# Expert numbers ahead of the places, gathers one step ahead, grouped turnings and scatterings, second places on GpSimd

### What is the reference?

```python
def moe_swiglu(h, w_router, w_gate, w_up, w_down):
    logits = jnp.einsum('bld,de->ble', h, w_router).astype(jnp.float32)
    top_val, top_idx = lax.top_k(logits, TOP_K)
    gate = jax.nn.softmax(top_val, axis=-1)
    combine = jnp.einsum('blk,blke->ble', gate, jax.nn.one_hot(top_idx, N_EXPERTS, dtype=jnp.float32)).astype(h.dtype)
    out = jnp.zeros_like(h)
    for e in range(N_EXPERTS):
        act = jax.nn.silu(h @ w_gate[e]) * (h @ w_up[e])
        out = out + combine[..., e:e + 1] * (act @ w_down[e])
    return out
```

### What does the change do?

DVE works out the expert numbers before the places and no longer builds the places of the second half: GpSimd does, with two comparisons and an addition for each of three token tiles, and signals `place_second`. TensorE and ScalarE read the expert numbers before the gathers, and TensorE runs 4 warming products before them. Gathers of the second half run one step ahead of the block that uses them. Both turnings of a chunk follow one block, the six scatterings of a quarter run in two groups of three, and the last scattering stands ahead of all norm parts.

```diff
@@ -260,7 +260,7 @@
         ml_den, ml_rows, ml_back = sem("ml_den"), sem("ml_rows"), sem("ml_back")
         LOGITS, LOGITS_TURNED, TURNED, POSITIONS = 1, 2, (3, 4, 6), 5
         ROUNDED, LOGIT_ROWS, TOK_HIGH, EXPONENTS = 1, 2, (3, 4, 6), 5
-        SELECTED, REDUCED, TOK_LOW, EXPERT_IDS, WEIGHTS = 1, 2, (3, 4, 5), 6, 7
+        SELECTED, REDUCED, TOK_LOW, EXPERT_IDS, WEIGHTS = 1, 2, (3, 5, 6), 4, 7
         gu_silu, gu_full, gu_high, gu_low, down_free = (sem(n) for n in (
             "gu_silu", "gu_full", "gu_high", "gu_low", "down_free"))
         place, slots_in, back = (sem(n) for n in ("place", "slots_in", "back"))
@@ -270,6 +270,7 @@
         turned_in = [sem("turned_in0"), sem("turned_in1")]
         y_out = sem("y_out")
         spread_dve, spread_act = ml_state, ssd_state
+        goals, place_second, GOALS0, PLACE_SECOND0 = ret_h, ml_h, DEPTH * RH, DEPTH * NH
         SPREAD_DVE0, SPREAD_ACT0 = DEPTH * NH, DEPTH * SP
 
         def values_of(l, g):
@@ -428,6 +429,8 @@
         steps_all, gt, eq = temp(272, 64), temp(336, 192), temp(528, 192)
         is_past, eid_f, of_place, slot_info = temp(720, 128), kept(54, OVER), kept(72, QUADS * NE), kept(120, N_INFO * QUADS)
         of_unit, place_weight = kept(176, QUADS * NE), kept(224, QUADS)
+
+        second_place = temp(1024, HALF)
 
         def token_part(n):
 
@@ -1283,7 +1286,7 @@
                 def gather(half, k):
 
                     if k == 0:
-                        pe.wait_ge(place, half + 1)
+                        pe.wait_ge(*((place, 1) if half == 0 else (place_second, PLACE_SECOND0 + 1)))
                     n = half * KT + k
                     b = (6, 7, 4, 5)[n % 4]
                     take_bank(b, gx_in, n + 1)
@@ -1363,31 +1366,33 @@
                             if u == QUADS - 1:
                                 ins.then_inc(m_scat, 1)
 
+                pe.wait_ge(rt_dve, EXPERT_IDS)
+                expert_of = [pe.value_load(eid[0:1, u:u + 1], min_val=0, max_val=NE - 1) for u in range(QUADS)]
+                warm(7, 4)
                 for k in range(KT):
                     gather(0, k)
-                pe.wait_ge(rt_dve, EXPERT_IDS)
-                expert_of = [pe.value_load(eid[0:1, u:u + 1], min_val=0, max_val=NE - 1) for u in range(QUADS)]
+                gather(1, 0)
                 for c_ in range(CHUNKS):
                     for k in range(KT):
-                        if c_ == 0:
-                            gather(1, k)
+                        if c_ == 0 and k + 1 < KT:
+                            gather(1, k + 1)
                         gate_up(c_, k)
                         if c_ == 0 and k == KT - 1:
                             slot_sums()
-                        if c_ and k in (3, 4):
-                            turn_half(c_ - 1, k - 3)
+                        if c_ and k == 4:
+                            for half in range(2):
+                                turn_half(c_ - 1, half)
                 for q_ in range(QUARTERS):
                     for f in range(F_TILES):
                         down(q_, f)
-                        if q_ == 0 and f in (3, 4):
-                            turn_half(CHUNKS - 1, f - 3)
-                        if q_ and 3 <= f < 3 + QUADS:
-                            scatter(q_ - 1, (f - 3,))
+                        if q_ == 0 and f == 4:
+                            for half in range(2):
+                                turn_half(CHUNKS - 1, half)
+                        if q_ and f in (5, 8):
+                            scatter(q_ - 1, range(f - 5, f - 2))
+                scatter(QUARTERS - 1, range(QUADS))
                 pe.wait_ge(m_add, KT - 3)
-                for j in range(4):
-                    norm_part((l + 1) * NORMS, j, last_sq)
-                scatter(QUARTERS - 1, range(QUADS))
-                for j in range(4, KT):
+                for j in range(KT):
                     norm_part((l + 1) * NORMS, j, last_sq)
 
 
@@ -1863,14 +1868,14 @@
                     act.wait_ge(m_add, j + 1)
                     act.activation(tile(last_sq, j), tile(xT, j), ACT.Square).then_inc(sq_ready, 1)
 
+                act.wait_ge(rt_dve, EXPERT_IDS)
+                expert_of = [act.value_load(eid[0:1, u:u + 1], min_val=0, max_val=NE - 1) for u in ACT_SPREAD]
                 for k in range(KT):
                     gathered(0, k)
-                act.wait_ge(rt_dve, EXPERT_IDS)
-                expert_of = [act.value_load(eid[0:1, u:u + 1], min_val=0, max_val=NE - 1) for u in ACT_SPREAD]
-                spread_weights(0)
                 for k in range(KT):
                     gathered(1, k)
-                    spread_weights(k + 1)
+                    spread_weights(k)
+                spread_weights(KT)
                 for c_ in range(1, CHUNKS):
                     for k in range(KT):
                         spread_weights(c_ * KT + k + 1)
@@ -2399,6 +2404,12 @@
                 st(dve.tensor_tensor(steps_all.rearrange("p (e j) -> p e j", e=NE), step.unsqueeze(1).to_broadcast(all8), counts.unsqueeze(2).to_broadcast(all8), ALU.is_lt))
                 st(dve.tensor_reduce(n_over, steps_all.rearrange("p (e j) -> p e j", e=NE), AX.X, ALU.add))
                 st(dve.tensor_tensor_scan(over_end, ones[:, 0:NE], n_over, 0.0, ALU.mult, ALU.add))
+                past3 = is_past.rearrange("p (i e) -> p i e", i=OVER)
+                over4 = [P, OVER, NE]
+                st(dve.tensor_tensor(past3, over_end.unsqueeze(1).to_broadcast(over4), mc[:, M_OVER:M_OVER + OVER].unsqueeze(2).to_broadcast(over4), ALU.is_le))
+                st(dve.tensor_reduce(eid_f, past3, AX.X, ALU.add))
+                st(dve.tensor_scalar(eid_f, eid_f, NE - 1.0, None, ALU.min))
+                dve.tensor_copy(eid[:, :], eid_f[0:1, :]).then_inc(rt_dve, 1)
                 st(dve.tensor_tensor(over_at, over_end, n_over, ALU.subtract))
                 st(dve.scalar_tensor_tensor(out=rest, in0=over_at, scalar=float(UNIT), in1=mc[:, M_REST:M_REST + NE], op0=ALU.mult, op1=ALU.add))
                 dve.scalar_tensor_tensor(out=off3, in0=pos3, scalar=UNIT - 0.5, in1=rest.unsqueeze(1).to_broadcast([P, 3, NE]), op0=ALU.is_gt, op1=ALU.mult)
@@ -2412,6 +2423,8 @@
                 dve.tensor_copy(goal3[0:NB, :, 2], chosen3[0:NB, :, 2])
                 st(dve.tensor_copy(goal3[32:32 + NB, :, 2], chosen3[0:NB, :, 2]))
 
+                dve.sem_inc(goals, 1)
+
                 def places_of(half):
 
                     a, z = half * HALF, (half + 1) * HALF
@@ -2424,13 +2437,6 @@
                 places_of(0)
                 token_low(1)
                 token_low(2)
-                past3 = is_past.rearrange("p (i e) -> p i e", i=OVER)
-                over4 = [P, OVER, NE]
-                st(dve.tensor_tensor(past3, over_end.unsqueeze(1).to_broadcast(over4), mc[:, M_OVER:M_OVER + OVER].unsqueeze(2).to_broadcast(over4), ALU.is_le))
-                st(dve.tensor_reduce(eid_f, past3, AX.X, ALU.add))
-                st(dve.tensor_scalar(eid_f, eid_f, NE - 1.0, None, ALU.min))
-                dve.tensor_copy(eid[:, :], eid_f[0:1, :]).then_inc(rt_dve, 1)
-                places_of(1)
                 moe_first, moe_used = r.at, tuple(r.used)
 
                 def spread_weights(n):
@@ -2654,6 +2660,13 @@
                     add_squares((l + 1) * NORMS, hT)
                     continue
 
+                pool.wait_ge(goals, GOALS0 + 1)
+                for tt in range(3):
+                    a, z = HALF, 2 * HALF
+                    st(pool.tensor_scalar(place_part(tt)[:, a:z], place_row[:, a:z], goal[:, tt:tt + 1], None, ALU.is_equal))
+                    st(pool.tensor_scalar(second_place, place_row[:, a:z], goal[:, 3 + tt:4 + tt], None, ALU.is_equal))
+                    ins = pool.tensor_tensor(place_part(tt)[:, a:z], f32(place_part(tt)[:, a:z]), second_place, ALU.add)
+                ins.then_inc(place_second, 1)
                 pool.wait_ge(slots_in, 1)
                 for u in range(QUADS):
                     ins = pool.tensor_scalar(back_part(u), token_row, slot_info[:, N_INFO * u:N_INFO * u + 1], None, ALU.is_equal)
```

### Where does the old version spend its time?

One profiled execution on the slowest core, in us unless ns is written; L12 is line 12 of the kernel. 1 busy time (PEld: TensorE's weight loads), 2 busy tenths in 40 slices (PEclk: granted clock), 3 DMA queues, 4 the chain that ended last, 5 costly groups with the idle time before them and its releaser, 6 DMA issues.

```text
span 1550.3 us, 37947 instructions
## 1 busy us (share of the span) xinstructions
PE 1493.3 (96%) x15655; PEld 1254.8 (81%) x15655; DVE 881.3 (57%) x1840; ACT 848.5 (55%) x1953; POOL 387.1 (25%) x346
## 2 busy tenths in 40 slices
PE   8999999999999999999999999999869999999998
PEld 8999876899889999999998769987745555556555
DVE  5966567564356565678856574732453444444444
ACT  5445566553455544554455674633435666666664
POOL 4994335320020000169913442200101000000000
PEclk9999999999999999999999999999979999999999
DMA  9545356664684464654553666657717999999993
GB/s 363 182 172 194 110 177 211 241 242 164 247 324 163 137 231 147 214 197 164 186 172 123 185 202 229 242 169 294 288 55 273 381 384 377 385 383 378 370 352 126
DMA packets 61885, 365.61 MB, mean 236 GB/s; under 512 B 7060, under 2 KB 11732, under 8 KB 24340
## 3 DMA queue, kind: packets, MB, share of 16 engines
q1 hardware_dynamic: 59524, 355.91, 63.0%
q0 software_dynamic: 2192, 7.28, 1.4%
HBM read 338.68 MB, written 24.48 MB: 234 GB/s over the span
## 4 chain that ended last, share of the span: by engine, by line
PE 86%; DVE 6%; ACT 3%; DMA 3%; issue 1%; ACTq 0%; SPq 0%; DVEq 0%
PE ps L1323 23%; PE ps L674 16%; PE ps L675 15%; PE ps L676 15%; DVE wL L333 2%; PE ps L1293 1%; DMA o_states_dram<-stream 1%; PE ps L1361 1%; PE ps L1085 1%; PE ps L971 1%; PE ps L1111 1%; PE ps L924 1%; DMA ring<-w_o_dram 1%; PE ps L652 1%; PE ps L1124 1%
## 5 line engine op out<-in xcount | busy, mean ns | idle before, releaser
L333 DVE TENSOR_TENSOR wL<-ring,wH 128x1024 fp32r<-128x1024 f32 x284 | 362.6, 1283 | 259.5 <-ACT wH L327 256.7
L674 PE MATMUL ps<-hH,wH 128*128 128x264 f32 x1344 | 383.7, 286 | 3.0 <-DVE hL L1923 2.6
L675 PE MATMUL ps<-hL,wH 128*128 128x264 f32 x1344 | 380.8, 283 | 0.0
L676 PE MATMUL ps<-hH,wL 128*128 128x264 f32 x1344 | 380.5, 283 | 0.0
L327 ACT ACTIVATE wH<-ring 128x1024 fp32r<-128x1024 f32 x284 | 297.6, 1053 | 87.4 <-PE ps L676 86.3
L674 PEld LDWEIGHTS ps<-hH,wH 128*128 128x128 f32 x1344 | 253.1, 188 | 7.9 <-issue 4.0
L675 PEld LDWEIGHTS ps<-hL,wH 128*128 128x128 f32 x1344 | 253.2, 188 | 0.1
L676 PEld LDWEIGHTS ps<-hH,wL 128*128 128x128 f32 x1344 | 252.0, 187 | 0.0
L674 PE MATMUL ps<-projR,wH 128*128 128x264 f32 (+1 forms) x816 | 234.5, 287 | 4.1 <-DVE projR L2246 2.0
L675 PE MATMUL ps<-projR,wH 128*128 128x264 f32 (+1 forms) x816 | 231.2, 283 | 0.0
L676 PE MATMUL ps<-projR,wL 128*128 128x264 f32 (+1 forms) x816 | 231.0, 283 | 0.0
(11 more groups left out here) (417 smaller groups left out, 2714.9 us busy)
## 6 DMA issues: line engine op xcount, KB each, us to landing
ring<-x_gu_dram SPq DMA_DIRECT2D x58, 1024.0 KB, 6.7
ring<-w_in_dram SPq DMA_DIRECT2D x56, 1024.0 KB, 4.9
stream<-x_gu_dram SPq DMA_DIRECT2D x30, 1024.0 KB, 6.4
ring<-x_down_dram SPq DMA_DIRECT2D x30, 1024.0 KB, 7.0
ring<-w_gu_dram SPq DMA_DIRECT2D x22, 1024.0 KB, 4.9
stream<-states_dram SPq DMA_DIRECT2D x32, 512.0 KB, 4.3
ring<-w_out_dram SPq DMA_DIRECT2D x16, 1024.0 KB, 5.0
o_states_dram<-stream SPq DMA_DIRECT2D x32, 512.0 KB, 5.2
```

Of the source, the lines that this page charges most:

```text
L333: dve.tensor_tensor(wL[:, buf * PIECE:buf * PIECE + n], slot(s, half * n, n), f32(wH[:, buf * PIECE:buf * PIECE + n]), ALU.subtract).then_ ...
L674: pe.matmul(dst, wh, high(k0 + k), start=k0 + k == 0, stop=False)
L675: pe.matmul(dst, wh, low(k0 + k), start=False, stop=False)
L676: ins = pe.matmul(dst, wl, high(k0 + k), start=False, stop=k0 + k == k_all - 1)
```

### How long did it take before?

| what | before |
| --- | --- |
| median of 3 runs | 1560.79 us (1556.18 to 1561.99) |
| profiled execution: time, span | 1552.14 us, 1550.3 us |
| TensorE busy, share of the span | 1493.3 us, 96% |
| DVE, ScalarE, GpSimd busy | 881.3, 848.5, 387.1 us |
| stretch from 1182 to 1400 us: TensorE busy, granted clock | 218.00 us, 1.00 |
| same stretch: DMA engines' mean busy share, rate | 0.98, 377 GB/s |
| stretch from 1142 to 1150 us: TensorE busy, granted clock | 3.91 us, 0.72 |
| stretch from 1150 to 1160 us: TensorE busy, granted clock | 8.67 us, 0.88 |
| a load of gate/up weights (1 MB), issue to landing: min, median, max | 4.8, 6.8, 8.3 us |
| whole span: TensorE's time in the chain that ended last | 86% |

### What happened to the run time?

Change in run time: -1.0%.

The changed kernel takes 1539.79 us (median of 7 runs, 1535.72 to 1547.49); the kernel before took 1555.65 us in runs beside it. The ratio is 0.9896, with a 95% interval of 0.9868 to 0.9924: 16 us less, 12 to 20 by the interval, and clear of the spread.

What follows compares the result with a forecast made beforehand. TensorE was taken to set the end: about 6 us from start and first chunk, 4 and 4 from grouping, 1 from the last scattering, 19 in sum, less 3, gives 16 us less, 1545 us, range 1537 to 1555.

Steps and rivals of the forecast that it cites:

- First chunk: First 8 gate/up blocks: each block's 0.67 us wait for its gather's copy goes; together with the start about 6 us.
- Start: Before the first expert product: products start about 2.5 us sooner, perhaps 2 us less low clock; with the first chunk about 6.
- GpSimd: Second-half places: nine GpSimd operations of about 1.3 us, 12 us in all, ready near 1142 us as the first gathers end.
- The forecast's way to a slower kernel: Second places: GpSimd takes 3.6 us an operation, TensorE stands some 20 us, time about 1568 us; chance of slower 0.04.
- Grouping: Turnings and scatterings: 11 of 22 and 12 of 18 pauses removed, about 0.35 us each, 4 and 4 us.
- The tail: End of the kernel: the last scattering placed ahead of the norm parts gives 1 us.
- The loads: Weight loads: 3 us taken off, as DMA queues are 98% busy at 377 GB/s and GpSimd may be somewhat late.

### Why was the prediction right, and where a step missed?

The main cause of the 16 us less is that TensorE, which sets the end of the expert stage, stands still less often at three kinds of places: in the first chunk of 8 blocks (6.2 us), before it (5.4 us, some 2 of them because block 0 now runs at full clock), and at each change between expert products and turnings or scatterings (6.2 us). The sum in the traces is 17.8 us; in the changed kernel's trace 1.7 us of it were lost again in an unchanged product that ran partly at a low clock. The forecast time, 1545 us, was reckoned from a median of 1560.79 us for the kernel before, which took 1555.65 beside the changed one; it is the difference of 16 us that came out.

**First chunk.** Predicted: the 0.67 us wait for a gather's own copy goes from each block, and one gather moves to the start, about 6 us. Right: blocks came 4.54 us apart before and 3.80 after, and the chunk took 6.2 us less. About 1 us of that is the gather that moved ahead of block 0. With the gathers alone put back in step, the chunk took 6.2 us longer again, and the whole expert stage 6.3 us in the trace, where the waits for the copies summed to 6.2.

**Start.** Predicted: the first product 2.5 us sooner with the expert numbers read early, and perhaps 2 us of low clock less. Right in size: counted from the copy of the router logits it started 26.89 us later before and 23.71 after, and block 0 took, from its start until its slot was free, 5.04 us before and 2.86 after. How it comes about was less well told. The gathers start 3.1 us later than before (13.59 us after the logits copy, 10.52 before), but from the first gather to the first expert product 16.4 us become 10.1, with one gather more in them: the standing of 1.32 and 2.77 us is gone, and copies two to eight of the gathers follow the first within 6.1 us where they took 8.0, as fewer gathers run at the low clock. The reading of the expert numbers put back, with the warming left out, cost 2.3 us; the warming left out cost 1.1. That leaves 1.9 of the 5.4 us, and it is block 0 itself: with both undone its first product starts 27.17 us after the logits copy, as late as before, yet it takes 2.85 us at full clock where it took 5.04 at the low one. Which part of the change keeps the clock up there is open. The low clock did not come back with the late reading alone, where TensorE stood 1.35 us before block 0, nor with the gathers in step, where it stood 1.70 us. Before, it stood 1.32 and 2.77 us with one gather between; putting both pauses back was not tried in one kernel.

**GpSimd.** Predicted: the second half of the places by GpSimd takes 1.3 us an operation, 12 us, and is ready just when the first gathers end. Right: the nine took 1.25 us on average, 11.7 us in all, and were ready at 1150.96 us of the trace, 1.6 us before TensorE began the first gather that needs them. What the prediction did not say is that this part brings nothing. With the second places built by DVE again the kernel took 1537.35 us, its ratio 0.9858 (0.9806 to 0.9910) overlaps the changed kernel's 0.9896 (0.9868 to 0.9924), and block 0 was over 0.3 us sooner. Either engine has the time, as the gathers of the first half cover it. The 0.3 us are the price of the overlap: the slowed DVE finished the low parts of the tokens late, and the first gather waited 0.48 us for them.
The page "SBUF — State Buffer" of the Trainium skill, section "Who interferes with whom", says that a DVE instruction with two inputs in SBUF contends with a GpSimd instruction that reads SBUF, and a DVE instruction in a two-port mode (a copy can be one) with GpSimd. The trace agrees: the two-input operation of the places took 0.82, 0.84 and 1.24 us beside GpSimd and 0.62 without, and five copies of 256 columns took 2.57 us where they take 1.10 elsewhere. The forecast's way to a slower kernel, 3.6 us an operation, did not come, as GpSimd itself was hardly slowed: its second comparison took 1.24 us beside the places of DVE and 1.26 beside operations on 27 columns or fewer.

**Grouping: the step that missed.** Predicted: a pause of 0.41 us leads every turning and scattering, each pause removed is worth 0.35 us net, so 4 us for the turnings, 4 for the scatterings, and 1 more for the last scattering ahead of the norm parts; 9 in all. Measured: 6.2 us. Three chunks with no odd block in them fell from 65.84 to 64.99 us, 0.28 a chunk for its one pause, which makes 3 us of the 4. The scatterings, with 12 of them in 20 down blocks, gave 2.6 us there (61.6 us to 59.0, block 102 to block 122) for 8 pauses, 0.33 each, so the 4 us for all 12 came out. Why a removed pause gives back less than its 0.41 us is not shown. The tail gave 0.1 us of its 1: TensorE has the same work in either order, 6.9 us from the last block to the last norm part before and 6.8 after, so the norm parts have only changed places with the scattering. These make 7.2 us. Some 0.9 are missing from the trace, since four single blocks behind block 8 took 0.1 to 0.5 us longer than their like (1.35 us together), and one before (0.45). With the grouping alone undone the last two stages took 6.9 us longer.
The page "TensorEngine Tiling (Array Packing)" of the Trainium skill, "Key Properties", says that changing the tiling mode drains TensorE. The rows agree: expert products work in tiles of 32 columns, turnings and scatterings on the full array, and each change to the latter shows 0.41 us of issue.

**The loads.** Predicted: 3 us off, because the DMA queues were 98% busy. Not borne out: the rate rose from 377 to 384 GB/s, a load's median landing from 6.8 to 7.4 us, and there were some 13 us for it; even the tightest load of the changed kernel had landed 4.5 us before TensorE was done with the block ahead of its own (5.0 before). With the grouping alone undone the chunk went back from 21.70 to 21.95 us, so it was TensorE's work that paced the loads. That the total still came out at 16 us is luck: the 3 us taken off for the loads stood in for what the grouping and the tail fell short of (9 predicted, 6.2 measured).

### What carries over to other kernels?

Where one engine's result goes round by another engine before its next step, issue it one step ahead: it removed the wait from every block of the first chunk. Count a removed pause by the distance between whole periods with and without it, not by the length of the pause; here it was worth 0.28 to 0.33 of 0.41 us. A DMA share of 98% does not show that loads bound a stage: compare the time from issue to landing with the time in which the load is needed. Work moved to an idle engine can slow the engine that stays on the path: GpSimd's 11.7 us took nothing off it and cost 0.3.

### What did the runs show of the hardware?

Reading six expert numbers into TensorE's registers is slow: DVE wrote them by 1136.9 us and the warming began at 1141.08, 4.2 us later. Read behind the gathers, the same numbers showed as 1.35 us of standing on TensorE and 2.42 us for ScalarE's five. Four warming products took 3.2 us at the low clock (granted 0.50). The first gather behind them still ran at it, and from the second on they came every 0.87 us; without them the second and third were copied out 1.60 and 1.15 us after the one before. Stages of equal code repeated from trace to trace to 0.1 us in the first chunk (30.20 to 30.24 in five kernels), while whole times of one kernel spread over 10 us and more; the small parts could be sized only in the traces.
